# Four panel slots in turn, merge gates ahead of the branch products, and VectorE's long steps a quarter group later

### Which function is being tuned?

```python
hn = rms_norm(h, g_mix)
proj = hn @ w_in                 # q, k/v of three branches, gates, u_raw, v_raw, merge_raw
o_nsa = nsa_attention(...)       # compressed, selected and window branch, 8 heads
o_gmlp = chunked_gmlp(u_raw, v_raw, ...)
mg = sigmoid(merge_raw)          # two gates of width 1024
y = mg[0] * (o_nsa @ w_nsa_out) + mg[1] * (o_gmlp @ w_gmlp_out)
h = h + y @ w_mix_out
h = h + memory_cross_attention(rms_norm(h, g_xattn), rms_norm(mem, g_mem), w_xq, w_xkv, w_xo)
h = h + peer_ffn(rms_norm(h, g_peer), ...)   # 8 heads, top 16 of 16384 experts for each token
return rms_norm(h, g_final)
# peer_ffn, per token and picked expert e: out += gate[e] * gelu(x . peer_u[e]) * peer_v[e]
```

### Which lines change?

Five edits. The two merge gates of the last two column blocks (6 and 7) are products of their own, placed ahead of the transposition of the last attention tile and of all `y` steps; the path that computed them inside `y` goes. The 16 panels from the first branch panel on (4 of the branches, 4 of mix, 4 of xq, 4 of xo) take four slots in turn; before, 18 panels did, with the merge panels 6 and 7 among them, and the xo panels took three slots. In the projections "vn" comes ahead of the "u" products and the second "hid" behind them. VectorE alone gets its own placement: the steps named in LONG, and what would overtake them, go one quarter group later. And ScalarE waits for the last softmax before it writes the gate that lies where attention scores lay.

```diff
--- before.py
+++ after.py
@@ -58,6 +58,7 @@
 BESIDE_GROUPS = 62
 EARLY_GATES = 6
 PROJECT_AT, SCORES_AT, TOPK_AT = 1, 3, 4
+LONG = ("kvc", "v", "vn", "vsw", "y", "mix", "xo", "t1")
 
 UNITS = [(t, br, h) for t in range(NT) for br in (1, 2) for h in range(HEADS)]
 PER_TILE = len(UNITS) // NT
@@ -84,7 +85,7 @@
     if ch == 0:
         return out + keys + values + gated + [("hid", ch, 0), ("hid", ch, 1), ("vn", ch)] + u + [("cmp", ch)]
 
-    out += gated + [("hid", ch, 0)] + u[:2] + [("hid", ch, 1)] + u[2:] + [("vn", ch), ("cmp", ch)]
+    out += gated + [("hid", ch, 0), ("vn", ch)] + u + [("hid", ch, 1), ("cmp", ch)]
     spatial, c = compression(ch)[:len(values)], compression(ch)[len(values):]
     out += spatial
     for i, step in enumerate(c):
@@ -127,11 +128,6 @@
         return out + [p[0], ("q", 1, 0)] + p[1:]
     out += tail + [("xo", ch, 0, i) for i in range(n)]
     return out + [it for i in range(n) for it in (("xo", ch, 1, i), p[i])] + p[n:]
-
-
-def gates_early(ch, c):
-
-    return ch == 0 or c < EARLY_GATES
 
 
 def results(it):
@@ -156,7 +152,7 @@
     if k == "mg":
         return [(f"m{it[3]}", ch, i)]
     if k == "y":
-        return [(r, ch, i) for r in (("a", "b") if gates_early(ch, i) else ("m0", "m1", "a", "b"))]
+        return [("a", ch, i), ("b", ch, i)]
     if k == "xop":
         return [("xo", ch, 0, 0), ("xo", ch, 1, 0)] if i == 0 else []
     if k == "xa":
@@ -189,8 +185,7 @@
     if k == "mg":
         return [("merge", ch, i)]
     if k == "y":
-        out = [("nsa_out", ch, i // 4), ("gmlp_out", ch, i // 4)]
-        return out if gates_early(ch, i) else out + [("merge", ch, i)]
+        return [("nsa_out", ch, i // 4), ("gmlp_out", ch, i // 4)]
     if k in ("mix", "xo"):
         return [(k, ch, 2 * i + j) for j in range(2)]
     if k == "xop":
@@ -244,7 +239,9 @@
     at = out.index(("c", 1, 0))
     cost = {"att": 2, "ot": 1, "c": 5, "ks": 5, "kw": 5, "vsw": 4, "mg": 5}
     out = out[:at] + spread(out[at:] + att, [("mg", 1, c, g) for c in range(EARLY_GATES) for g in range(2)], cost)
-    return out + [("ot", 1, NT - 1)] + [("y", 1, c) for c in range(KD)] + memory_part(1)
+    out += [("mg", 1, c, g) for c in range(EARLY_GATES, KD) for g in range(2)]
+    out.insert(out.index(("mg", 1, EARLY_GATES, 1)), ("ot", 1, NT - 1))
+    return out + [("y", 1, c) for c in range(KD)] + memory_part(1)
 
 
 FIRST, SECOND = first_part(), second_part()
@@ -271,6 +268,17 @@
     return out
 
 
+def a_stretch_later(beside):
+
+
+    out, least = [[[] for _ in range(4)] for _ in range(ALL0)], 0
+    for at in range(4 * ALL0):
+        for it in beside[at // 4][at % 4]:
+            least = min(4 * ALL0 - 1, max(least, at + (it[0] in LONG)))
+            out[least // 4][least % 4].append(it)
+    return out
+
+
 def panel_turns():
 
 
@@ -284,7 +292,9 @@
     turns = [(p, i % 5) for i, p in enumerate(first)]
     n_own = second.index(("nsa_out", 1, 0))
     turns += [(p, i % 3) for i, p in enumerate(second[:n_own])]
-    turns += [(p, i % 3 if p[0] == "xo" else (0, 1, 2, 5)[i % 4]) for i, p in enumerate(second[n_own:])]
+
+    a, b, c = (n_own % 3, (n_own + 1) % 3, (n_own + 2) % 3)
+    turns += zip(second[n_own:], (a, b, 5, c) * 3 + (5, c, a, b))
     seen, last, out = [0] * 6, [None] * 6, []
     for p, s in turns:
         out.append((p, s, seen[s], last[s]))
@@ -516,6 +526,7 @@
         slot_of = {p: (s, n) for p, s, n, _ in turns}
         bank_of, last_before, last_results = psum_turns()
         BESIDE = interleaved()
+        BESIDE_DVE = a_stretch_later(BESIDE)
 
         def panel(name, k, n):
             return W[slot_of[name][0]][:, :].rearrange("p (k n) -> p k n", k=k, n=n)
@@ -1013,22 +1024,20 @@
                     cols(it, i, lambda k: mnT[:, k, :], MEM)
                 elif key == "xv":
                     rows(it, lambda k: mnT[:, k, it[3] * P:(it[3] + 1) * P])
-                elif key in ("mg", "y"):
-                    if key == "mg" or not gates_early(ch, i):
-                        name = ("merge", ch, i)
+                elif key == "mg":
+                    name, g = ("merge", ch, i), it[3]
+                    has_panel(pe, name)
+                    wp = panel(name, KD, 256)
+                    product((f"m{g}", ch, i), lambda k: wp[:, k, g * P:(g + 1) * P], hn, KD, w)
+                elif key == "y":
+                    pe.wait_ge(ot_ready, t0 + n)
+                    pe.wait_ge(og_ready, t0 + n)
+                    for r, pan, src in (("a", "nsa_out", oT[ch]), ("b", "gmlp_out", uT[ch])):
+                        name = (pan, ch, i // 4)
                         has_panel(pe, name)
-                        wp = panel(name, KD, 256)
-                        for g in (it[3:] or range(2)):
-                            product((f"m{g}", ch, i), lambda k: wp[:, k, g * P:(g + 1) * P], hn, KD, w)
-                    if key == "y":
-                        pe.wait_ge(ot_ready, t0 + n)
-                        pe.wait_ge(og_ready, t0 + n)
-                        for r, pan, src in (("a", "nsa_out", oT[ch]), ("b", "gmlp_out", uT[ch])):
-                            name = (pan, ch, i // 4)
-                            has_panel(pe, name)
-                            wp = panel(name, 4, 512)
-                            product((r, ch, i), lambda k: wp[:, k, i % 4 * P:(i % 4 + 1) * P], lambda k: src[:, k, :],
-                                    4, w)
+                        wp = panel(name, 4, 512)
+                        product((r, ch, i), lambda k: wp[:, k, i % 4 * P:(i % 4 + 1) * P], lambda k: src[:, k, :],
+                                4, w)
                 elif key == "mix":
                     pe.wait_ge(y_ready, KD * (ch + 1))
                     rows(it, lambda k: yT[ch][:, k, it[3] * P:(it[3] + 1) * P])
@@ -1274,10 +1283,13 @@
                     free(act.activation(oT[ch][:, :, own_cols(i)], src, ACT.Copy), it)
                 elif key == "xk":
                     free(act.activation(xkT[:, i, :], need(act, it)[:, 0:MEM], ACT.Copy), it)
-                elif key == "mg" or key == "y" and not gates_early(ch, i):
-                    for g in (it[3:] or range(2)):
-                        src = need(act, (f"m{g}", ch, i))
-                        free(act.activation(gate_of(ch, i, g), src[:, 0:w], ACT.Sigmoid), (f"m{g}", ch, i))
+                elif key == "mg":
+                    g = it[3]
+                    src = need(act, (f"m{g}", ch, i))
+                    if ch and i == EARLY_GATES and g == 0:
+
+                        act.wait_ge(probs_ready, len(UNITS))
+                    free(act.activation(gate_of(ch, i, g), src[:, 0:w], ACT.Sigmoid), (f"m{g}", ch, i))
                 elif key == "xq":
                     free(act.activation(xqT[ch][:, i, :], need(act, it)[:, 0:w], ACT.Copy), it)
                 elif key == "xa":
@@ -1742,12 +1754,12 @@
                         if j == 0:
                             dve.wait_ge(u0_loaded[G % UG0], 16 * GE0 * (G // UG0 + 1))
                         dots([U0[G % UG0][:, j, :]], hp0[:], k * GE0 + j, dots0_done)
-                        beside(BESIDE[G][2 * j])
+                        beside(BESIDE_DVE[G][2 * j])
                     if G >= LAG0:
                         add_row0(G - LAG0, j)
                     if G < ALL0:
                         if j == 0:
-                            beside(BESIDE[G][1])
+                            beside(BESIDE_DVE[G][1])
                 if G >= ALL0:
                     continue
                 if G == 0:
@@ -1756,7 +1768,7 @@
                     topk0(hd + 1)
                 if hd + 1 < PH and k == TOPK_AT + 1:
                     gate0(hd + 1)
-                beside(BESIDE[G][3])
+                beside(BESIDE_DVE[G][3])
 
             def weigh1(g):
                 dve.wait_ge(gelu1_done, g + 1)
```

### Where does the old version spend its time?

The page is one execution under the profiler, slowest core; times in us unless marked ns, Lnnn a source line. Parts: engine busy times, 40 slices in busy tenths (PEclk is TensorE's granted clock), DMA queues, the critical chain, the costliest instruction groups (busy, mean ns, idle before and its releaser), DMA issues.

```text
span 2007.2 us, 19090 instructions
## 1 busy us (share of the span) xinstructions
PE 1700.2 (85%) x6064; PEld 1034.5 (52%) x6064; DVE 1228.2 (61%) x3103; ACT 569.7 (28%) x1258; POOL 1033.8 (52%) x1072
## 2 busy tenths in 40 slices
PE   7999989989999988868669999878878777777786
PEld 7989867766565667637434444333333333332332
DVE  1123136578877747765866656677666766676664
ACT  2263211035565213231222222321321222222221
POOL 0000014435343334524577776577777777777773
PEclk9799999799797998979779999998898999999899
DMA  9435548968665868755799999999999999999996
GB/s 383 169 147 213 208 148 318 367 218 319 226 207 186 299 255 323 262 194 201 244 408 421 420 420 420 418 418 419 419 420 419 419 419 419 419 418 419 420 420 251
DMA packets 165843, 656.89 MB, mean 327 GB/s; under 512 B 18672, under 2 KB 18928, under 8 KB 152944
## 3 DMA queue, kind: packets, MB, share of 16 engines
q0 software_dynamic: 147456, 536.94, 68.4%
q1 hardware_dynamic: 17136, 109.31, 14.2%
q10 hardware_dynamic: 1152, 9.44, 1.2%
HBM read 653.51 MB, written 2.10 MB: 327 GB/s over the span
## 4 chain that ended last, share of the span: by engine, by line
DMA 18%; PE 12%; DVE 9%; POOL 9%; issue 4%; ACT 1%; DVEq 0%; POOLq 0%; SPq 0%; ACTq 0%
DMA V<-peer_v_dram,row_no 13%; PE bank L1148 9%; POOL U L709 4%; DMA U<-peer_u_dram,row_no 4%; POOL V L709 4%; DVE U L1702 4%; PE bank L1098 2%; DMA pw<-peer_w_dram 0%; ACT diag L1337 0%; DVE h L1722 0%; DVE hot L1671 0%; DVE hot L1673 0%; DVE sel L1675 0%; DVE h L1801 0%; ACT L1309 0%
## 5 line engine op out<-in xcount | busy, mean ns | idle before, releaser
L1148 PE MATMUL bank<-V,diag 128*128 128x512 f32 x1520 | 735.2, 641 | 178.8 <-DMA V<-peer_v_dram,row_no 177.0
L709 POOL DMA_INDIRECT U<-peer_u_dram,row_no x512 | 514.6, 1005 | 341.4 <-DVE dot L1702 218.3
L709 POOL DMA_INDIRECT V<-peer_v_dram,row_no x512 | 506.4, 989 | 316.1 <-DVE h L1722 175.2
L1148 PEld LDWEIGHTS bank<-V,diag 128*128 128x128 f32 x1520 | 303.8, 205 | 598.1 <-issue 356.6
L1702 DVE CUSTOM_DVE_ANT_0 U<-U,bank 128x1024 f32<-128x1024 f32 x384 | 445.6, 1216 | 134.8 <-DMA U<-peer_u_dram,row_no 134.8
L802 PE MATMUL bank<-hnT,W 128*128 128x128 f32 (+1 forms) x960 | 231.5, 402 | 6.2 <-DMA W<-w_panels_dram 5.3
L802 PEld LDWEIGHTS bank<-hnT,W 128*128 128x128 f32 x960 | 155.3, 204 | 72.7 <-issue 19.1
L1702 DVE CUSTOM_DVE_ANT_0 U<-U,hp 128x1024 f32<-128x1024 f32 x128 | 156.1, 1220 | 18.7 <-DMA U<-peer_u_dram,row_no 18.6
L1722 DVE SCALAR_TENSOR_TENSOR h<-V,wgt,h 128x1024 f32<-128x1024 f32 x128 | 164.0, 1281 | 0.4
L1384 ACT ACTIVATE gel<-dot 128x4 f32<-128x4 f32 x96 | 19.6, 205 | 499.6 <-DVE dot L1702 499.5
L714 POOL COPY row_no<-eidx 128x16 uint32<-128x16 uint32 x32 | 8.5, 265 | 270.7 <-DVE eidx L1678 270.6
(11 more groups left out here) (211 smaller groups left out, 1949.3 us busy)
## 6 DMA issues: line engine op xcount, KB each, us to landing
W<-w_panels_dram SPq DMA_DIRECT2D x84, 1024.0 KB, 7.3
pw<-peer_w_dram SPq DMA_DIRECT2D x8, 1152.0 KB, 8.5
pw<-peer_w_dram ACTq DMA_DIRECT2D x8, 1152.0 KB, 9.0
U<-peer_u_dram,row_no POOLq DMA_INDIRECT x512, 7.6
V<-peer_v_dram,row_no POOLq DMA_INDIRECT x512, 7.5
h<-x_dram SPq DMA_DIRECT2D x7, 512.0 KB, 8.4
gain<-gains_dram SPq DMA_DIRECT2D x7, 512.0 KB, 10.3
out_dram<-hp SPq DMA_DIRECT2D x4, 512.0 KB, 6.3
```

The source lines that it names most:

```text
L709: pool.indirect_dma_start(dst, None, table, bass.IndirectOffsetOnAxis(ap=row_no[:, slot, e:e + 1], axis=0)).then_inc(signal, 16)
L1148: mm = pe.matmul(bank[:, OUT1[i] + n, :], diag1[:, g % 2, j, :], V1[g % VG][:, j, n * 512:(n + 1) * 512], start=(k == 0 and j == 0), stop= ...
```

### How fast was the old version?

| | |
|---|---|
| time, median of 3 runs | 2008.1 us (2007.2 to 2009.34) |
| profiled execution: its time, its span | 2008.92 us, 2007.2 us |
| PE busy | 1700.2 us, 85% |
| VectorE busy | 1228.2 us, 61% |
| GpSimd busy | 1033.8 us, 52% |
| ScalarE busy | 569.7 us, 28% |
| HBM read over the span | 653.51 MB, 327 GB/s |

### What was predicted before the run?

Transfers bound the kernel from 1050 us on, a chain of dense layers on PE before that. 9.2 - 2 + 2 - 2 + 3 = 10 us off 2008 gave 1998 us, 8 times in 10 between 1988 and 2007.

### Did it help?

New time over old: 0.9854, so faster.

The changed kernel takes 1977.24 us (median of 4 runs, 1975.85 to 1979.15); the kernel before took 2008.37 us beside it. The ratio is 0.9854, 95% interval 0.9838 to 0.987: 31 us, or 1.5%, faster.

The account below looks back on a forecast made before the run.

Parts of the forecast that it names:

- The step that failed was the first one: Dense layers before 1050 us: a chain on PE, whose idle time there was taken as time of the kernel.
- 3 us for earlier gathers and small holes: Gain of 3 us from earlier gathers and from merge gates that fill small holes.
- 9.2 us less 2: PE's panel waits at mix (5.21 us) and fourth xo panel (3.96 us) go, 9.2 us; 2 us of mix's wait stays.
- the last 2 us at mix: Part of mix's panel wait kept, since branch products of blocks 4 to 7 last 21 us where they lasted 42.
- The merge gates only move.: Merge gates: PE does the same products, so no gain of their own from moving them.
- 2 us for what follows the first search of tile 1: VectorE's dot or row done ahead of that search takes 1.2 to 2.4 us off what follows; counted as 2 us.
- The counterweight, 2 us: PE's waits for VectorE, as 10.11 us for xpn, keep part of PE's gain; 2 us taken off.
- The last stage, bound by transfers and left alone: From 1050 us to the end, tiles 1 to 3: DMA share 1.00 at 410 GB/s; gains only by starting earlier.

### Why was the prediction wrong?

The prediction was 1998 us, 10 us faster, with 1988 as its low bound. Measured: 1977.2 us, 31 us faster. The direction was right and the size a third of what came.

**Main cause.** The 31 us come from the dense layers ahead of the last stage, which went from 593.8 to 563.4 us. Of these 30.4 us, 21.5 are PE busy time: the same products ran at a higher granted clock. Three parts of the change bring the gain, by taking away stops of PE and half-speed products behind stops. The new order of the projections, vn (the normalised v of the gMLP branch) ahead of the u steps, brings about 12 us: with the old order of the projections put back alone the kernel took 1989.1 us. Slots and moved gates together bring about 14 us: without both it took 1991.5 us. The shift of VectorE's steps brings 11 us on top of the others (1988.3 us without it) and 3 us alone (2004.2 us against 2007.5 us). Put in one after the other they give 2007.5 us before, 2004.2 with the shift, 1991.5 with the new order of the projections as well, 1977.2 with slots and gates too. That the shift is worth more at the end of the chain than at its start is measured, and explained only in part: with the gates out of the y steps PE has to wait for VectorE's last y, 7.3 us without the shift and 4.5 with it, while in the kernel before that place was taken by a wait for a panel, which the shift does not touch. Another 4 us came up in the attention, and why was not followed up.

**What the time is made of.** PE idle fell by 8.9 us, PE busy by 21.5 us, for the same products, at a granted clock of 0.91 instead of 0.89. The step that failed was the first one, which took PE's idle time in the dense layers as time of the kernel. It took the busy time as fixed, while most of the gain lay there. A stop costs its own length and the half-speed products behind it. Where one was put in, it showed alone: with the old rule for the slots PE stood 5.12 us for a panel, and the next eight products took 5.22 us instead of 2.74, so 5.1 us cost 7.6.

**The projections were not priced.** The prediction had 3 us for earlier gathers and small holes in one, and no term for the order of vn, u and hid (products of the compression's hidden layer). Measured 12 us. The trace of before showed the reason: ScalarE's root for vn, 0.30 us long, stood behind the last u activation, VectorE stood 16.75 us for it, and PE then 3.31 us ahead of the spatial products. With only hid's place put back the kernel took 1979.4 us, so the place of vn carries about 10 of the 12 us (1989.1 against 1979.4 us), and the rest is within the scatter.

**Slots: 9.2 us less 2.** The prediction took away the two waits for panels, at mix and at the fourth xo panel, and left 2 us of the first. The sum was too small and half of it in the wrong place. At mix 0.7 us came out: the wait for the panel (5.21 us) went, and one of 4.53 us for VectorE's last y came up. It was not hidden there before, when the last y was done 1.3 us after the last branch product; with the gates gone from between the branch products VectorE falls 4.5 us behind. At the xo products the wait of 3.96 us and the slow products behind it went, and the stretch from there to the last stage fell by 7.4 us. That the last 2 us at mix would stay because of a panel was wrong as well: no wait for a panel is left there.

**"The merge gates only move."** True of the products, and moving them alone is worth nothing: with gates ahead and old slots the kernel took 1990.5 us, with neither 1991.5. But as steps of their own they are priced in the placement of all dense steps, and with them moved VectorE's search stops PE at another place in the attention (that the placement does it is argued from the program). The next gate, within which the clock comes back, now starts 5.7 us behind the stop and not 19.7. From the first attention product to the last branch product PE was busy 12.0 us less; in every kernel with the gates ahead this was 223 to 227 us, in every one without about 235. With the old slots most of this gain went to a new wait of 5.12 us for the first branch panel and the slow products behind it.

**VectorE's shift: 2 us for what follows the first search of tile 1.** The prediction had that search, which starts the last stage, come earlier. This did not come: VectorE stands 7.6 us ahead of that search where it stood 8.0, and the last stage is as long as before. The time at the mix and xo additions did fall, 46.9 to 29.4 us.

**The counterweight, 2 us.** The prediction took this off for waits of PE for VectorE that would stay. As a kind they did: before, a search of 8.2 us made PE wait 10.11 us for xpn (the attention weights of the memory part); now the search of the head before makes it wait 11.97 us for xn (the normalised tile ahead of the xq products), where it stood 4.93. In those two stages together this comes to 3 us in favour of the changed kernel (idle time 13.1 to 18.4 us up to the xq products, 24.7 to 16.6 us up to the xo products), by where the searches fall. No part of the change aims at it, but it goes with the gates: with them ahead PE stands 12 to 13 us for xn and never over 3 for xpn, with them inside y 10.1 us for xpn.

**The last stage, bound by transfers and left alone**, held: 1044.4 and 1044.9 us.

### What carries over to other kernels?

Price a stop of PE by its length and by the products behind it that run at the lower clock; compare PE's busy time for the same products, not only its idle time. Where engines run in program order, look for a short step of one engine that was placed behind steps that wait for another: 0.3 us of ScalarE held VectorE for 16.75 us here. And when products are moved, redo the turns of their buffers: moving alone gained nothing until the slots fitted it.

### What did the runs show that was not expected?

A stop of 3.7 us was followed by 19.7 us at half clock, with PE busy 19.66 us of them; one of 5.1 us by 5.7 us. The longer stop had the shorter stretch at half clock behind it, and in both the clock came back within the first gate that followed. And parts of one change, taken away singly, cost 12, 14 and 11 us of a gain of 31 us. With 3 to 6 us of scatter on each the sum alone would not show that their worths depend on each other, but the shift's 3 us alone and 11 us on top of the rest do. A likely reason, argued and not shown, is that every gain in an early layer also moves the places at which VectorE's searches of 8.2 us fall on the later ones.
